# Every load into weight slots 1, 3, 5 and 7 is issued by GpSimd instead of SyncE

## The chip, the cores and the metric

The kernel runs on all 8 NeuronCores of one Trainium2 chip. Each core computes 64 of the 512 positions of the output from its own window of the input; the cores don't talk to each other, and every core reads all weights for itself. The metric is the device time of the slowest core in microseconds, lower is better. A core has five engines with instruction streams of their own: TensorE (PE), VectorE (DVE), ScalarE (ACT), GpSimd (POOL) and SyncE (SP, which here issues transfers only). Transfers run on 16 DMA engines per core, whichever engine issues them.

## The reference

One layer of a streaming encoder, in float32. Cut to what matters:

```python
mod = silu(c) @ ada_w + ada_b                       # six rows of modulation: shift, scale, gate, twice
h = rms_norm(x, norm_mix_g) * (1 + sc1) + sh1
z = h @ w_in + b_in                                 # x_rnn, g_rnn, x_pool, g_br
xr = causal_dwconv(x_rnn, conv_w, conv_b)
ya = rg_lru(xr, lru_wa, lru_ba, lru_wx, lru_bx, lru_lambda) * gelu(g_rnn)   # 8 heads of 256
yb = multiscale_pool(x_pool, pool_w, pool_b, pool_scale)
merged = gate_a * (ya @ proj_a) + gate_b * (yb @ proj_b)
x = x + gt1 * (merged @ w_out)
h = rms_norm(x, norm_ffn_g) * (1 + sc2) + sh2
u_act, u_lin = split(causal_dwconv(h @ w_up, ffn_conv_w, ffn_conv_b))
x = x + gt2 * ((silu(u_act) * u_lin) @ w_down)
out = rms_norm(x, final_g)
```

SEQ is 512, D 2048, D_FF 5632. The weights are some 368 MB, read once by each core.

## The kernel before

**Units and slots.** All weights come in units of 1 MB (128 partitions x 2048 float32; `w_lru` units are half of that). `stream()` writes the order of the 349 units by hand: 12 blocks of the modulation matrix (`ada`, 8 units each), mixed with the units of the eight recurrent heads (`x`, two per head, and `g`, the gate weights of a head, from `w_lru`); then the chunks `gr`, `xp`, `pw`, `gb`, `ga`, `pb`, `pa`, `wo`, and eleven groups of `ua`, `ul` and `dn` (12 units a group). `slots()` gives each unit a slot of `raw`. Up to unit 123, `ada` units take turns in slots 0 to 6 (and 10 in the first four blocks), `x` and first `gr` units in 7, 8 and 9, and each `g` unit goes to slot 10. From unit 124 on all units take turns in slots 0 to 8, nine in a row.

**What a unit goes through.** An `ada` unit is used from `raw` by PE (`unit_sum`, line 593) or by DVE (`mac_row`, lines 1149 and 1152). A `dn` unit is used by PE (`down`, line 717). Each other unit is split into a high part, which ACT writes (`high`, line 840, into `w_hi`), and a low part, which DVE writes over the raw data (`weight_low`, line 1138, `w_lo`), and PE multiplies with both (lines 568 to 570 and 574 to 576).

**Who issues.** SyncE's program walks through the units in the order of the stream. `used(before)` names the semaphore that says when the unit that was in this slot before has been used: `pe_summed`, `mac` or `unit_done`. So SyncE waits, for each unit, until its slot is free, and issues one transfer; a later unit whose slot is free already stands behind that wait. The input `x` (four quarters `xT`), parameters, gate biases and `x_own` are issued by the same program in between.

**GpSimd** writes a few constants at the start, then waits for the last `h_lo` tile and writes the three zero columns ahead of `z` (line 547), and at the end scales the output by the last gain (line 553).

Of the kernel before, what the change touches and what calls it, by code (L numbers as in the profile page):

```python
# [34 lines left out]
NT, FT = D // P, D_FF // P  # L35
# [11 lines left out]
HALF = AC // P  # L47


SLOTS = 13  # L50
LATE_HI = 9
G_SLOT = LATE_HI + 1
# [152 lines left out]
def build(nc):  # L205
    def dram(name, shape, kind="ExternalInput"):
# [8 lines left out]
    w_of = {  # L215
        "ada": dram("ada_w", [len(BLOCKS), AQ, P, UNIT]),
        "x": dram("w_x", [HEADS, 2, P, UNIT]),
        "g": dram("w_lru", [HEADS, 1, P, UNIT // 2]),
        "gr": dram("w_gr", [NQ, 4, P, UNIT]),
        "xp": dram("w_xp", [NQ // 2, 4, P, UNIT]),  # L220
        "pw": dram("w_pool", [1, 1, P, UNIT]),
        "ga": dram("w_ga", [NQ, 4, P, UNIT]),
        "gb": dram("w_gb", [NQ, 4, P, UNIT]),
# [10 lines left out]
    units = stream()  # L234
    raw_at, hi_at = slots()
# [11 lines left out]
    with ctx:  # L247
# [13 lines left out]
        raw, _ = at("raw", [P, LATE_HI + 2, UNIT], F32, 0)  # L261
        w_lo, _ = at("w_lo", [P, LATE_HI + 2, UNIT], F32R, 0)
# [4 lines left out]
        hi_f, _ = at("hi_f", [P, NT, WIN], F32, o)  # L267
        h_lo, o3 = at("h_lo", [P, NT, WIN], F32R, o2)
        lo_f, _ = at("lo_f", [P, NT, WIN], F32, o2)
# [17 lines left out]
        PAD = TAPS - 1  # L287
        xr_hi, after_rows = at("xr_hi", [P, 2, WIN], F32R, o3)
        rows, _ = at("rows", [P, 2, MC], F32, o3)
# [136 lines left out]
        def used(key):  # L426

            name, a, b = key
            if name == "ada":
                return (pe_summed, pe_units.index((a, b)) + 1) if on_pe(a, b) else (mac, macs_before(a, b + 1))  # L430
            return unit_done, w_at[key] + 1

        def loaded(key, j=0):

            return (last_half_in, 16) if j else (raw_in[raw_at[key][0]], 16 * raw_at[key][1])
# [11 lines left out]
        def halves(key):  # L447

            n, parts = w_of[key[0]].shape[3], 2 if key == w_keys[-1] else 1
            return [slice(j * n // parts, (j + 1) * n // parts) for j in range(parts)]  # L450
# [45 lines left out]
        @block.sync  # L496
        def _(sp):
            def load(key):
                slot, _, before = raw_at[key]
                if before:  # L500
                    sp.wait_ge(*used(before))
                for j, half in enumerate(halves(key)):
                    sp.dma_start(raw[:, slot, half], w_of[key[0]][key[1], key[2], :, half]).then_inc(loaded(key, j)[0], 16)

            sp.dma_start(par[:], params).then_inc(params_in, 16)
            for q in range(NQ):
                qs = slice(q * QT, (q + 1) * QT)
                load(units[q])
                sp.dma_start(xT[:, qs], x_t[q]).then_inc(x_in[q], 16)
            sp.dma_start(const[:], consts).then_inc(consts_in, 16)  # L510
            for key in units[NQ:]:
                load(key)
                if key == ("gr", 2, 0):

                    sp.wait_ge(unit_done, w_at[("x", HEADS - 1, 1)] + 1)
                if key in (("gr", 3, 0), ("gr", 3, 2), ("gb", 0, 1), ("gb", 0, 3)):
                    n = (("gr", 3, 0), ("gr", 3, 2), ("gb", 0, 1), ("gb", 0, 3)).index(key)
                    sp.dma_start(gate_b_in[:, 4 * n:4 * n + 4], gate_bias[:, 4 * n:4 * n + 4]).then_inc(bias_in[n], 16)
                if key == ("gb", 0, 0):

                    sp.wait_ge(rec_kept, HEADS)
                    sp.dma_start(par_ffn[:], params_ffn).then_inc(ffn_in, 16)
                if key == ("gb", 1, 0):

                    sp.wait_ge(pooled_lo_made, len(WINDOWS))
                    sp.dma_start(x_own[:], x_own_t).then_inc(x_own_in, 16)
            for n in range(0, NQ, 2):
                sp.wait_ge(out_made, n + 1)
                sp.dma_start(out_t[:, n * QT:(n + 1) * QT], out_sb[:, n * QT:(n + 1) * QT]).then_inc(out_done, 16)
            sp.wait_ge(out_done, 16 * NQ)  # L530


        @block.gpsimd
        def _(pool):
            pool.memset(ones[:], 1.0).then_inc(const_ready, 1)
            pool.memset(token[:], 1.0).then_inc(token_set, 1)
            pool.memset(eps[:], EPS).then_inc(eps_set, 1)
            pool.memset(ident[:], 0.0).then_inc(const_ready, 1)
            pool.wait_ge(const_ready, 2)
            pool.affine_select(out=ident[:], in_=ident[:], compare_op=ALU.not_equal, fill=1.0, base=0,  # L540
                               pattern=[[-1, P]], channel_multiplier=1).then_inc(const_ready, 1)
            pool.wait_ge(const_ready, 3)
            pool.tensor_tensor(both[:], ident[:, 0:OWN], ident[:, OWN:], ALU.add).then_inc(const_ready, 1)


            pool.wait_ge(h_lo_ready, NT)
            pool.memset(z[:, :, 0:PAD], 0.0).then_inc(pads_ready, 1)

            for n in range(NQ):

                ts = slice(QT * n, QT * (n + 1))
                pool.wait_ge(x3_made, n + 1)
                pool.tensor_tensor(out_sb[:, ts], x2[:, ts, EXT - OWN:], over(col("g_out", QT * n, QT), OWN), ALU.mult
                                   ).then_inc(out_gained, 1)
# [562 lines left out]
        def _(v):  # L1117
# [15 lines left out]
            def weight_low(key):  # L1133
                if key[0] == "dn":
                    return
                full, hi, lo = split_of(key)
                v.wait_ge(hi_made, split_at[key] + 1)
                v.tensor_tensor(lo, full, hi.bitcast(F32), ALU.subtract).then_inc(lo_made, 1)  # L1138
# [310 lines left out]
            for t in range(NT // 2, NT, 2):  # L1449
                h_low(t)  # L1450
                h_low(t + 1)
                mac_row(*rows_left.pop(0))
                if t == NT - 4:
                    weight_low(("x", 1, 1))
            for h in range(HEADS):
                ada, keys = ada_of(h), period_keys(h)
                if h:
                    macs(*ada[0])
                mask_edges(h)
                if h:  # L1460
                    macs(*ada[1])
                convolve(h)
                if h:
                    weight_low(keys[0])
                    lru_input(h - 1)
                macs(*ada[3])
                xr_low(h)
                weight_low(keys[1])
                if h:
                    lru_var(h - 1)  # L1470
                    modulation(EARLY + h - 1)
                macs(*ada[5])
                weight_low(keys[2])
                if h:
                    lru_rooted(h - 1)
                macs(*ada[6])
                if h:
                    lru_scan(h - 1)
# [136 lines left out]
```

## Time and profile before

| | |
|---|---|
| time, median of 3 runs | 1121.34 us (1117.04 to 1139.36) |
| span of the profiled execution, slowest core | 1127.6 us (the cores: 1121.6 to 1127.6) |
| PE busy | 979.2 us, 87% |
| DVE busy | 809.7 us, 72% |
| ACT busy | 597.9 us, 53% |
| POOL busy | 3.8 us |
| moved by DMA | 369.38 MB, mean 328 GB/s |

Of the profiled execution the page gives the span alone, from the first to the last instruction of the slowest core. It is 6.3 us above the median of the runs, and within their spread. "DMA share" below is the mean busy share of the core's 16 DMA engines.

### The profile page before, as it was taken

What the parts mean: (1) busy time and instruction counts of PE and PEld (TensorE: products, weight loads), DVE (VectorE), ACT (ScalarE), POOL (GpSimd) and SP (SyncE); (2) the same over time, 40 slices, a digit from 0 to 9 for tenths busy, and PEclk for the clock granted to TensorE, in tenths of its full rate; (3) what the DMA queues carried; (4) which work ended last, traced back from release to release, by engine and by line L of the source; (5) the groups of instructions that cost most, each with busy time, mean ns of one, the idle gap of its engine ahead of it and who ended that gap; (6) DMA issues with size and microseconds to landing.
All of it is one profiled execution on the core that took longest, in us unless ns stands there. A gap on an engine that the chain in (4) does not pass through costs nothing.

```text
span 1127.6 us, 11058 instructions; the slowest of 8 cores (1121.6 to 1127.6 us)
## 1 busy us (share of the span) xinstructions
PE 979.2 (87%) x4312; PEld 571.0 (51%) x4312; DVE 809.7 (72%) x848; ACT 597.9 (53%) x542; POOL 3.8 (0%) x15
## 2 busy tenths in 40 slices
PE   4649689999999677999999989999898889888987
PEld 1106367777777344565555545554354335444553
DVE  2456388898898858987888877796667566656673
ACT  2132345656556658866666666674445433544452
POOL 0000000000000000000000000000000000000000
PEclk9758699999999898989999999999998889888989
DMA  9999999999999979999999999999999999999994
GB/s 287 334 337 336 334 336 284 338 333 339 336 333 330 333 259 331 331 331 334 339 340 337 337 339 336 339 338 331 337 347 333 336 343 338 336 339 342 330 336 174
DMA packets 53280, 369.38 MB, mean 328 GB/s; under 512 B 5836, under 2 KB 7788, under 8 KB 9196
## 3 DMA queue, kind: packets, MB, share of 16 engines
q1 hardware_dynamic: 52940, 368.41, 97.1%
q8 instruction: 34, 0.56, 0.2%
q10 hardware_dynamic: 288, 0.26, 0.1%
q14 instruction: 18, 0.15, 0.0%
HBM read 368.12 MB, written 0.52 MB: 327 GB/s over the span
## 4 chain that ended last, share of the span: by engine, by line
DMA 26%; PE 21%; DVE 8%; ACT 5%; issue 2%; DVEq 0%; ACTq 0%
DMA raw<-w_ua 15%; PE ps L568 7%; PE ps L570 6%; PE ps L569 6%; DVE w_lo L1138 6%; ACT w_hi L840 4%; DMA raw<-w_gb 4%; DMA raw<-w_wo 2%; DMA raw<-w_ga 2%; DMA raw<-w_pa 2%; DMA raw<-w_dn 2%; PE ps L717 1%; PE ps L733 0%; ACT L960 0%; PE ps L736 0%
## 5 line engine op out<-in xcount | busy, mean ns | idle before, releaser
L1138 DVE TENSOR_TENSOR w_lo<-raw,w_hi 128x2048 fp32r<-128x2048 f32 (+1 forms) x209 | 467.9, 2248 | 133.8 <-ACT w_hi L840 133.2
L840 ACT ACTIVATE w_hi<-raw 128x2048 fp32r<-128x2048 f32 (+1 forms) x209 | 391.7, 1881 | 254.9 <-DMA raw<-w_ua 92.7
L569 PE MATMUL ps<-w_hi,h_hi 128*67 128x512 f32 (+2 forms) x704 | 286.6, 407 | 0.0
L570 PE MATMUL ps<-w_lo,h_hi 128*67 128x512 f32 (+2 forms) x704 | 286.5, 407 | 0.0
L568 PE MATMUL ps<-w_hi,h_hi 128*67 128x512 f32 (+1 forms) x480 | 199.1, 415 | 52.9 <-DVE w_lo L1138 52.5
L1152 DVE SCALAR_TENSOR_TENSOR acc<-raw,cact,acc 128x1024 f32<-128x1024 f32 x92 | 118.0, 1283 | 63.8 <-DMA raw<-ada_w 62.1
L570 PEld LDWEIGHTS ps<-w_lo,h_hi 128*67 128x67 f32 (+2 forms) x704 | 100.8, 143 | 70.4 <-issue 9.2
L569 PEld LDWEIGHTS ps<-w_hi,h_hi 128*67 128x67 f32 (+2 forms) x704 | 101.4, 144 | 61.7 <-issue 7.3
L568 PEld LDWEIGHTS ps<-w_hi,h_hi 128*67 128x67 f32 (+1 forms) x480 | 68.8, 143 | 115.6 <-DVE w_lo L1138 72.9
L568 PE MATMUL ps<-w_hi,h_lo 128*66 128x512 f32 (+1 forms) x224 | 92.6, 413 | 24.0 <-DVE w_lo L1138 24.0
L574 PE MATMUL ps<-h_hi,w_lo 128*128 128x512 f32 x256 | 104.4, 408 | 7.9 <-DVE h_lo L1131 4.8
L575 PE MATMUL ps<-h_hi,w_hi 128*128 128x512 f32 x256 | 101.4, 396 | 0.0
L576 PE MATMUL ps<-h_lo,w_hi 128*128 128x512 f32 x256 | 101.3, 396 | 0.0
L593 PE MATMUL ps<-raw,cact 128*32 128x512 f32 x352 | 54.7, 708 | 31.6 <-DMA raw<-ada_w 27.4
L717 PE MATMUL ps<-raw,uf 128*64 128x512 f32 x352 | 80.8, 599 | 0.7 <-DMA raw<-w_dn 0.7
L574 PEld LDWEIGHTS ps<-h_hi,w_lo 128*128 128x128 f32 x256 | 49.1, 192 | 32.7 <-issue 12.6
L568 PEld LDWEIGHTS ps<-w_hi,h_lo 128*66 128x66 f32 (+1 forms) x224 | 32.1, 143 | 52.3 <-DVE w_lo L1138 30.7
L576 PEld LDWEIGHTS ps<-h_lo,w_hi 128*128 128x128 f32 x256 | 49.0, 192 | 10.8
L575 PEld LDWEIGHTS ps<-h_hi,w_hi 128*128 128x128 f32 x256 | 49.2, 192 | 9.6
L846 ACT ACTIVATE sums<-ps 128x512 f32<-128x512 f32 x12 | 7.1, 593 | 84.5 <-PE ps L601 84.5
L717 PEld LDWEIGHTS ps<-raw,uf 128*64 128x64 f32 x352 | 23.1, 136 | 44.0 <-issue 39.9
L593 PEld LDWEIGHTS ps<-raw,cact 128*32 128x32 f32 x352 | 8.0, 116 | 57.4 <-DMA raw<-ada_w 39.5
(166 smaller groups left out, 775.9 us busy)
## 6 DMA issues: line engine op xcount, KB each, us to landing
raw<-ada_w SPq DMA_DIRECT2D x96, 1024.0 KB, 19.6
raw<-w_ua SPq DMA_DIRECT2D x44, 1024.0 KB, 19.7
raw<-w_ul SPq DMA_DIRECT2D x44, 1024.0 KB, 21.2
raw<-w_dn SPq DMA_DIRECT2D x43, 1024.0 KB, 18.8
raw<-w_x SPq DMA_DIRECT2D x16, 1024.0 KB, 18.2
raw<-w_gr SPq DMA_DIRECT2D x16, 1024.0 KB, 13.5
raw<-w_gb SPq DMA_DIRECT2D x16, 1024.0 KB, 19.8
raw<-w_ga SPq DMA_DIRECT2D x16, 1024.0 KB, 20.1
```

Of the source, the lines that this page charges most:

```text
L568: pe.matmul(out, a_lo, b_hi, start=start, stop=False)
L569: pe.matmul(out, a_hi, b_hi, start=False, stop=False)
L570: return pe.matmul(out, a_hi, b_lo, start=False, stop=stop)
L574: pe.matmul(out, w_l, b_hi, start=start, stop=False)
L575: pe.matmul(out, w_h, b_hi, start=False, stop=False)
L576: return pe.matmul(out, w_h, b_lo, start=False, stop=stop)
L593: mm = pe.matmul(ps[j * TILE:(j + 1) * TILE, ada_bank(i)], small["cact"][:, t:t + 1].broadcast_to([P, TILE]), w[:, j * MC:(j + 1) * MC], s ...
L717: mm = pe.matmul(ps[half, DOWN_BANK + n], uf[:, g % 2, t], down_weights(key, t), start=g == 0 and t < 2, stop=g == GROUPS - 1 and t >= QT - 2)
L840: act.activation(hi, full, ACT.Copy).then_inc(hi_made, 1)
L846: act.activation(sums[:], ps[:, ada_bank(i)], ACT.Copy).then_inc(sums_kept, 1)
L1138: v.tensor_tensor(lo, full, hi.bitcast(F32), ALU.subtract).then_inc(lo_made, 1)
L1152: v.scalar_tensor_tensor(s, w, c, s, ALU.mult, ALU.add).then_inc(mac, 1)
```

## The change

Loads whose slot is 1, 3, 5 or 7 are left out of SyncE's program. GpSimd gets a loop of its own over the same units, in the same order, with the same waits for the slot and the same landing semaphores, right after its constants. 146 of the 349 units have such a slot: 46 of the first 124, and 100 of the last 225. All other transfers stay on SyncE in the order they had. GpSimd would reach the zero columns of `z` late now, so that memset moves to DVE, behind its last `h_lo` tile.

```diff
+POOL_SLOTS = (1, 3, 5, 7)
...
         @block.sync
             def load(key):
                 slot, _, before = raw_at[key]
+                if slot in POOL_SLOTS:
+                    return
                 if before:
                     sp.wait_ge(*used(before))
...
         @block.gpsimd
-            pool.wait_ge(h_lo_ready, NT)
-            pool.memset(z[:, :, 0:PAD], 0.0).then_inc(pads_ready, 1)
+            for key in units:
+                slot, _, before = raw_at[key]
+                if slot not in POOL_SLOTS:
+                    continue
+                if before:
+                    pool.wait_ge(*used(before))
+                for j, half in enumerate(halves(key)):
+                    pool.dma_start(raw[:, slot, half], w_of[key[0]][key[1], key[2], :, half]).then_inc(loaded(key, j)[0], 16)
...
         @block.vector
+            v.wait_ge(h_lo_ready, NT)
+            v.memset(z[:, :, 0:PAD], 0.0).then_inc(pads_ready, 1)
             for h in range(HEADS):
```

**First place: SyncE around the gate weights of the second head** (unit 50, the second `w_lru` row of the program; `ada_w` are modulation units, `w_x` units of a head, and the bracket is the semaphore waited for). Before, on SP:

```order
L503 DMA raw<-w_lru 128x1024 [waits unit_done]
L503 DMA raw<-ada_w 128x2048 [waits pe_summed]
L503 DMA raw<-ada_w 128x2048 [waits mac]
L503 DMA raw<-w_x 128x2048 [waits unit_done]
L503 DMA raw<-ada_w 128x2048 [waits mac]
L503 DMA raw<-ada_w 128x2048 [waits pe_summed]
L503 DMA raw<-ada_w 128x2048 [waits mac] x2
L503 DMA raw<-w_x 128x2048 [waits unit_done]
```

After, on SP:

```order
L506 DMA raw<-w_lru 128x1024 [waits unit_done]
L506 DMA raw<-ada_w 128x2048 [waits mac]
L506 DMA raw<-ada_w 128x2048 [waits pe_summed]
L506 DMA raw<-ada_w 128x2048 [waits mac]
L506 DMA raw<-w_x 128x2048 [waits unit_done]
```

And on POOL, in the same stretch of the stream:

```order
L556 DMA raw<-ada_w 128x2048 [waits mac]
L556 DMA raw<-ada_w 128x2048 [waits pe_summed]
L556 DMA raw<-w_x 128x2048 [waits unit_done]
L556 DMA raw<-ada_w 128x2048 [waits mac] x4
L556 DMA raw<-ada_w 128x2048 [waits pe_summed]
L556 DMA raw<-w_x 128x2048 [waits unit_done]
```

Of the seven loads that stood behind the wait for the `w_lru` slot ahead of the next `w_x` of slot 8, four (units 51, 53, 54 and 56) are now on POOL, which has no `w_lru` rows.

**Second place: the end of the heads, where the `gr` and `xp` chunks begin** (units 123 to 135). Before, on SP:

```order
L503 DMA raw<-w_gr 128x2048 [waits unit_done]
L503 DMA raw<-w_gr 128x2048 [waits mac]
L503 DMA raw<-w_gr 128x2048 [waits pe_summed]
L503 DMA raw<-w_gr 128x2048 [waits unit_done] x2
L503 DMA raw<-w_xp 128x2048 [waits mac]
L503 DMA raw<-w_xp 128x2048 [waits pe_summed]
L503 DMA raw<-w_xp 128x2048 [waits mac] x2
L503 DMA raw<-w_xp 128x2048 [waits pe_summed]
L503 DMA raw<-w_xp 128x2048 [waits unit_done] x3
```

After, on SP:

```order
L506 DMA raw<-w_gr 128x2048 [waits unit_done]
L506 DMA raw<-w_gr 128x2048 [waits pe_summed]
L506 DMA raw<-w_gr 128x2048 [waits unit_done]
L506 DMA raw<-w_xp 128x2048 [waits mac] x2
L506 DMA raw<-w_xp 128x2048 [waits pe_summed]
L506 DMA raw<-w_xp 128x2048 [waits unit_done]
```

And on POOL:

```order
L556 DMA raw<-ada_w 128x2048 [waits pe_summed]
L556 DMA raw<-w_gr 128x2048 [waits mac]
L556 DMA raw<-w_gr 128x2048 [waits unit_done]
L556 DMA raw<-w_xp 128x2048 [waits pe_summed]
L556 DMA raw<-w_xp 128x2048 [waits mac]
L556 DMA raw<-w_xp 128x2048 [waits unit_done] x2
```

Two `w_xp` loads (slots 1 and 3) no longer stand behind the wait for the fourth `w_gr` unit of its chunk (slot 8).

## Rows read from the trace of the kernel before

**Rows 1.** The page: span, engines, DMA share by slices, queues

```profile
span 1127.6 us, 11058 instructions; the slowest of 8 cores (1121.6 to 1127.6 us)
PE 979.2 (87%) x4312; PEld 571.0 (51%) x4312; DVE 809.7 (72%) x848; ACT 597.9 (53%) x542; POOL 3.8 (0%) x15
...
DMA  9999999999999979999999999999999999999994
...
q1 hardware_dynamic: 52940, 368.41, 97.1%
q8 instruction: 34, 0.56, 0.2%
```

**Rows 2.** Table of stretches: from:to us, PE, PEld, DVE, ACT, POOL, clock, DMA share, GB/s

```profile
170.00:180.00 10.00, 10.00 (x49) 6.82 (x48) 9.01 (x13) 5.38 (x9) 0.00 (x0) 1.00 0.75 223
400.00:410.00 10.00, 6.61 (x29) 3.23 (x30) 8.06 (x7) 5.82 (x4) 0.00 (x0) 0.93 0.72 251
410.00:420.00 10.00, 10.00 (x49) 5.08 (x47) 2.25 (x1) 6.38 (x11) 0.00 (x0) 0.90 0.63 197
1110.00:1120.00 10.00, 9.49 (x57) 5.10 (x56) 2.29 (x11) 3.11 (x6) 1.23 (x2) 1.00 0.16 66
...
190.00:370.00 180.00, 178.39 (x851) 129.66 (x850) 155.15 (x149) 106.50 (x122) 0.00 (x0) 1.00 1.00 335
...
800.00:1100.00 300.00, 261.01 (x1096) 135.57 (x1094) 193.06 (x237) 136.04 (x89) 0.00 (x0) 0.91 1.00 338
```

**Rows 3.** Timeline of SP's issues, 155 to 190 us

```profile
157.35 3.53 SPq L503 DMA_DIRECT2D raw<-ada_w  x2
173.12 0.33 SPq L503 DMA_DIRECT2D raw<-w_lru  x1
...
176.01 2.30 SPq L503 DMA_DIRECT2D raw<-ada_w  x4
```

**Rows 4.** Timeline of SP's issues, from 395 us and from 385 us

```profile
403.93 8.08 SPq L503 DMA_DIRECT2D raw<-w_gr  x2
...
412.05 7.64 SPq L503 DMA_DIRECT2D raw<-w_xp  x7
```

**Rows 5.** Timeline of ACT and DVE, 400 to 428 us

```profile
402.99 1.91 ACT L840 ACTIVATE w_hi<-raw 128x2048 fp32r<-128x2048 f32 x1 [8.62 <-DMA raw<-w_gr]
...
424.20 2.29 DVE L1138 TENSOR_TENSOR w_lo<-raw,w_hi 128x2048 fp32r<-128x2048 f32 x1 [11.95 <-ACT w_hi L840]
```

**Rows 6.** Transfers issued from 430 to 470 us

```profile
DMA to landing us min/median/max: 11.5/13.1/16.3
```

**Rows 7.** Waits of ACT, 205 to 370 us: total, times, longest

```profile
ACT w_hi L840 <- DMA raw<-w_x: 28.1, 9, 4.5
```

**Rows 8.** SP's waits over the whole span, the largest

```profile
SPq L503 <- PE ps L570: 558.2, 181, 12.2
```

**Rows 9.** The chain that ended last, two of its links

```profile
864.53 19.57 DMA raw<-w_ua
...
901.98 20.04 DMA raw<-w_ua
```

**Rows 10.** DMA issues by line: count, KB each, us to landing

```profile
raw<-w_ua SPq DMA_DIRECT2D x44, 1024.0 KB, 19.7
```

**Rows 11.** Timeline of PE near the start

```profile
31.82 3.70 PE L757 MATMUL ps<-lo_f,ones 128*128 128x512 f32 x8 [0.82 <-ACT lo_f L1017]
...
35.46 2.78 PE L593 MATMUL ps<-raw,cact 128*32 128x512 f32 x24
```

**Rows 12.** Timeline of DVE near the start

```profile
8.06 0.75 DVE L1149 TENSOR_SCALAR acc<-raw,cact 128x1024 f32<-128x1024 f32 x1 [3.43 <-DMA raw<-ada_w]
8.85 1.28 DVE L1152 SCALAR_TENSOR_TENSOR acc<-raw,cact,acc 128x1024 f32<-128x1024 f32 x1
```

**Rows 13.** Timeline of POOL around 148 us

```profile
148.43 0.10 POOL L547 MEMSET z<- 128x6 f32 x1 [146.35 <-DVE h_lo L1131]
```

**Rows 14.** Timeline of PE near the end

```profile
1110.62 1.94 PE L717 MATMUL ps<-raw,uf 128*64 128x512 f32 x8 [0.51 <-DMA raw<-w_dn]
```

## The prediction

> **What bounds the kernel now.** I read the page first. PE is busy 87% of the span, but the DMA row shows a 9 in all slices but two and the last, and SyncE's transfers fill 97.1% of the 16 engines' span [rows 1]. Is that the bound, or only a full queue? Three views agree. The table of stretches has a DMA share of 1.00 at 335 and 338 GB/s over 190 to 370 and 800 to 1100 us [rows 2]. The chain of waits goes through a load of `w_ua` once in each FFN group: from 864.53 to 901.98 is 37.45 us for 12 units, 3.12 us a unit, which is 1.049 MB at 336 GB/s [rows 9]. And a load takes 19.7 us from issue to landing [rows 10], so 19.7 / 3.12 = 6.3 of the nine slots are in flight and 2.7 are in use. SyncE waits for PE 558 us in all [rows 8], but those are waits for a slot behind a deep queue, and they cost nothing. The kernel is bound by bytes; the other engines have little slack, not none.
>
> So time can come only from stretches in which the DMA engines idle. There are three. From 170 to 180 us the share is 0.75, 2.5 us idle. From 400 to 420 it is 0.72 and 0.63, 2.8 + 3.7 = 6.5 us. And from 1110 on, 0.16, the transfers are over and the last products run [rows 2]. The first two have one shape: SyncE stands 12 us before one slot, and when it comes free the loads behind it go out with hardly a wait. At 173.12 it issues `w_lru`, and by 178.3 the seven loads behind it [rows 3]. At 412.05 seven `w_xp` go out in 7.64 us [rows 4]. Their slots had been free for a while; the order of the queue held them.
>
> **The change, part by part.** *Issuing.* 146 issues leave SyncE. One takes 0.33 us there, up to 2.30 / 4 = 0.58 in a burst [rows 3]. SyncE waits far longer than it issues, so this gives 0 us. On GpSimd the cost of an issue is not in this trace. From below it is 0 (a wait is all it has in between), from the nearest row 0.33 to 0.58 us. What counts is the budget: four of nine slots are GpSimd's, nine units take 9 x 3.12 = 28.1 us, so it has 7.0 us for each load, and nothing else is queued on it between its constants and the last scaling. Anywhere up to some 5 us an issue is hidden by SyncE's half of the queue. I take 0.
>
> *The first gap.* From 160.9 to 173.12 SyncE waits for the `w_lru` slot. Units 51, 53, 54 and 56 go to GpSimd. All of them were issued within 5 us of 173.12 in the old program without a wait worth the name, so their slots were free by then, and at least two will be issued ahead of it. Two loads are 6.2 us of transfer against 2.5 us idle: the gap closes. Of that I count 2 us as gained. ACT waits for `w_x` nine times, 28.1 us in all, from 205 to 370 us [rows 7]; the stage behind the gap is waiting for DMA, and takes what comes earlier.
>
> *The second gap.* Until 412.05 SyncE waits for slot 8. `w_xp` of slots 1 and 3 move to GpSimd, behind its own `w_gr` of slot 7, which went at 403.93 us even in the old order [rows 4]. Two loads more at 404 are 6.2 us of transfer against 6.5 us idle. But what follows does not wait for these bytes. ACT gets its first `w_gr` after 8.62 us of waiting at 402.99, then goes through the last head's decay, and DVE idles 11.95 us until 424.20 for ACT [rows 5]; the units that land in between stand in their slots. From 430 to 470 us a load lands 13.1 us after its issue, not 19.7 [rows 6], so only 4 slots are in flight and 5 are held by the compute engines. If the transfers are 6 us ahead there, they find the slots taken and wait. How much survives depends on whether PE, DVE and ACT catch up before about 600 us. Bounds 0 and 6.2 us; I take 3, the middle, as neither end has a row of its own.
>
> *The start.* Both queues are filled at once now. The fourth quarter of `x` had four `ada` loads ahead of it; now it has two on SyncE and shares the engines with three of GpSimd's, one load more, so its squares and the sum on PE come 3.1 us later. PE takes its first `ada` unit at 35.46 us, behind that sum [rows 11], and only then do its slots come free: 38.6 instead. Issued by then are 9 units of `ada` and 4 of `x`, 13 x 3.12 = 40.6 us of transfer. The queue holds out 2 us longer than the delay: 0 us. Past those 2 us each further one would cost itself.
>
> *The zero columns.* The memset takes 0.10 us [rows 13], now on DVE, and its wait is for DVE's own last tile. Behind it stands the convolution of the first head, at a time when transfers are 20 us deep: 0, at most 0.2 us.
>
> *The tail.* The last product but two waits for its load until 1110.62 [rows 14]; the last four units lie in slots 1, 2, 3 and 4. If GpSimd's queue runs ahead, SyncE's two still land last, one unit apart as before, and the rest is PE, ACT and DVE. 0, at worst one load later, 3.1 us.
>
> *Two queues on one set of engines.* They share HBM and the 16 engines, and I expect the same 336 GB/s in total. Which of two queues is served first decides only which unit comes early: in 28.1 us both get their nine units through as long as neither is empty while the other is blocked. The stage rates of the trace, 335 and 338 GB/s, differ by 1%, so I allow 1% each way, 11 us, without taking either.
>
> The sum: 2 + 3 = 5 us less. The profiled execution's span would go from 1127.6 to 1122.6; against the median, 1121.3 - 5 = 1116 us. A difference under about 2%, 22 us, is at the edge of what measuring this kernel can tell from none.
>
> Here the Trainium skill speaks against the change. "DMA: Bandwidth & Descriptors", section "Issuing engines are not separate DMA queues", says that transfers from SP, ACT and GpSimd run on the same 16 engines and interleave, and that issuing from several saves only the sequencer's time. By that alone the time stays 1121. My 5 us rest on something else, the waits in SyncE's order.
>
> **A port that DVE could hold.** DVE has two forms on 128x1024 float32: one input takes 0.75 us, two take 1.28 [rows 12]. The first is the fast form, and only 12 such start a block of `ada`: 9 us in all. Nearly all of DVE's 809.7 us are the slow form. Even if every op held GpSimd up until its end, a 2.29 us op [rows 5] fits in the 7.0 us budget three times. So I put 0 on it. "SBUF — State Buffer", section on the doors into the memory, warns that GpSimd can't write its descriptors while DVE runs a two-port mode, and that a wait lasts until that op ends. By the page it would be these 12 ops; no row here shows such a wait.
>
> **Rivals.** *No gain at all*, 1121 us: the compute chain at 403 to 424 us swallows the second gap, the first is lost likewise. For it: PE at 178.4 of 180 us in the heads [rows 2], 13.1 us of latency behind the second gap. Against: ACT does wait for DMA in the heads.
>
> *Slower by order*, about 1138 us. While SyncE stands before a `w_lru` slot, GpSimd fills the engines with loads that are needed later; then `w_lru`, the next `ada` and the `w_x` of SyncE share with these and land one load, 3.1 us, later. The wait of ACT for `w_x` would grow by it in each of seven heads: 22 us, less the 5. For it: those 28.1 us of waits. Against: what GpSimd loads early needn't be loaded later, so a loss must show as idle DMA, and the share there is 1.00 with none to spare or lose unless slots run out. It decides from the point where the delay repeats instead of happening once.
>
> *Slower by the byte*, about 1150 us: a GpSimd load keeps the engines busy longer than SyncE's. From 22 / 146 = 0.15 us a load on it counts as slower; I price it at 0.2 us, 29 us. The nearest rows for another kind of queue: q1 takes 97.1% for 368.41 MB, 0.26% a MB, the instruction queue 0.2% for 0.56 MB, 0.36% a MB [rows 1]. That rounded row would give +35% on 146 units, 160 us; it is a queue of small fetches, and I keep it as the far end only.
>
> *Much faster*, below 1099: two streams move more than one. The best of the rows is 338 GB/s at a share of 1.00, and nothing in it shows room; 2.5% more would give 1093.
>
> *The change doesn't do what it says*: excluded, GpSimd's program has the 146 loads ahead of its last scaling.
>
> **How the numbers follow.** Forecast, 1108 to 1120: 0.45. No gain, 1120 to 1126: 0.20. Slower by order, 1126 to 1145: 0.13. Slower by the byte, 1135 to 1190: 0.13. Faster than the gaps allow, below 1108: 0.09. For 8 in 10 the range runs from 1103 to 1146: it leaves out most of the last and the upper part of the byte case. Within it lie the 1% bounds. Faster by over 2% (under 1099): 0.06. Slower by over 2% (over 1144): 0.15. Within: 0.79.
>
> **What would show it.** Right: a share near 1.00 from 170 to 180, above 0.8 from 400 to 420, POOL waits like SP's, `w_ua` landing under 20 us for GpSimd's and about 20 for SyncE's, the FFN link of the chain still 37.4 us. Wrong: a group over 38 us at a share of 1.00 (the byte case); new idle slices between 190 and 370 us (the order case); PE's first `ada` unit later than 41 us. The forecast falls if GpSimd needs 7 us or more for a load.

## The result and the profile after

The changed kernel takes 1153.41 us, the median of 5 runs (1146.42 to 1154.87), against 1121.34 before (also five, 1117.04 to 1139.36). The ratio is 1.0285, with a 95% interval of 1.024 to 1.0331. It is slower; 1116 had been forecast. Comparisons here leave disturbed executions out, so a ratio need not be that of the medians beside it. The profiled execution is the shortest of the five (1146.42 us), and its span is 17.0 us above that of before: the traces show about half of what the medians differ by.

The page after, the span, four engines' sums and the transfers [rows 1]:

```profile
span 1144.6 us, 11058 instructions; the slowest of 8 cores (1123.2 to 1144.6 us)
...
PE 990.2 (87%) x4312; PEld 583.2 (51%) x4312; DVE 805.5 (70%) x849; ACT 591.0 (52%) x542; POOL 80.9 (7%) x160
...
DMA  9999999799979969999999999999999999999994
...
q1 hardware_dynamic: 31916, 215.31, 56.0%
q0 software_dynamic: 21024, 153.10, 39.2%
```

Two things stand out. Two slices that were full are not (the eighth and the twelfth), and the fifteenth, the only one but the last below 9 before, went from 7 to 6. All lie in the first two fifths of the span. And the cores, within 6.0 us of each other before, lie 21.4 us apart; the time is that of the slowest. The per-byte price is the same on both queues: 56.0% / 215.31 MB and 39.2% / 153.10 MB are both 0.26% a MB, as in [rows 1].

The table of stretches after, same columns as [rows 2]:

```profile
170.00:180.00 10.00, 8.44 (x32) 6.30 (x34) 9.86 (x11) 3.22 (x4) 2.11 (x4) 0.71 0.94 265
210.00:220.00 10.00, 10.00 (x50) 6.75 (x47) 8.98 (x10) 5.72 (x7) 0.53 (x1) 1.00 0.28 79
190.00:370.00 180.00, 174.43 (x807) 127.17 (x806) 142.70 (x139) 100.52 (x116) 10.55 (x20) 0.96 0.89 298
400.00:410.00 10.00, 4.62 (x11) 2.09 (x9) 1.88 (x3) 5.91 (x7) 0.00 (x0) 0.67 0.99 342
410.00:420.00 10.00, 5.37 (x19) 3.10 (x20) 9.63 (x9) 4.73 (x4) 0.00 (x0) 0.57 0.89 339
420.00:430.00 10.00, 9.16 (x44) 5.26 (x43) 9.93 (x8) 3.97 (x4) 1.58 (x3) 1.00 0.07 29
420.00:545.00 125.00, 111.00 (x508) 68.11 (x507) 103.48 (x93) 93.23 (x97) 8.99 (x17) 0.95 0.92 311
800.00:1100.00 300.00, 263.83 (x1106) 134.97 (x1105) 192.97 (x234) 133.97 (x89) 23.26 (x44) 0.94 1.00 339
```

The first gap is closed: 0.94 instead of 0.75 on this core, 0.94 or more on all eight. The second is not. From 400 to 420 us this core has 0.99 and 0.89 instead of 0.72 and 0.63, but only because it is late: the gap now lies at 420 to 430 us, with a share of 0.07. These two rows take it in as a whole, before and after:

```profile
380.00:450.00 70.00, 50.24 (x201) 28.38 (x202) 51.92 (x41) 46.72 (x50) 0.00 (x0) 0.83 0.91 301
380.00:450.00 70.00, 48.97 (x213) 28.26 (x212) 49.19 (x42) 41.59 (x45) 3.69 (x7) 0.83 0.84 291
```

The eight cores had 0.91 to 0.97 there before and have 0.83 to 0.88 now: on average 10 us of idle engines instead of 4. GpSimd's issues on this core show what stood in the way:

```profile
393.25 0.53 POOL L556 DMA_DIRECT2D raw<-w_gr  x1 [1.76 <-DVE acc L1161]
427.46 0.53 POOL L556 DMA_DIRECT2D raw<-w_gr  x1 [33.69 <-PE ps L579]
427.98 1.06 POOL L556 DMA_DIRECT2D raw<-w_xp  x2
```

The two `w_xp` loads that should have gone early stood behind GpSimd's own `w_gr` of slot 7, whose slot came free at 427 us and not at 404.

The last stage is what it was (1.00 at 339 GB/s). Most of the loss is in the recurrent heads: from 190 to 370 us the DMA share fell from 1.00 to 0.89, 0.11 x 180 = 20 us of idle engines. Over 200 to 370 us the eight cores had 0.99 to 1.00 before and have 0.89 to 0.96 now.

Not all of this core's 20 us is due to late loads. It and core 5 had a granted TensorE clock of 0.81 from 150 to 200 us (0.71 at 170 to 180), where the other six had 1.00 but for two stretches of 0.83. At 210 to 220 us PE is busy throughout and the DMA engines are idle for 7 us (share 0.28), while GpSimd waits until 217.25 us for PE to free a slot: there PE is what is behind. Over 200 to 370 us the clock is 0.97 to 0.99 on the eight cores and was 1.00 before; on this core it fell to 0.70 at 300 to 310 us, after PE had been busy for only 6.24 of the 10 us from 290 on.

How long a load takes from issue to landing, by the queue it is on (count, KB each, median us) [rows 10]:

```profile
raw<-ada_w SPq DMA_DIRECT2D x57, 1024.0 KB, 22.1
raw<-ada_w POOLq DMA_DIRECT2D x39, 1024.0 KB, 13.9
...
raw<-w_ua SPq DMA_DIRECT2D x23, 1024.0 KB, 16.0
raw<-w_ua POOLq DMA_DIRECT2D x21, 1024.0 KB, 11.7
```

The same matrix takes 22.1 us on SyncE's queue and 13.9 on GpSimd's. Does anybody wait for it? The loads issued from 200 to 370 us, SyncE's first:

```profile
  ACT w_hi L849: 35.6, 6
  DVE acc L1161: 22.2, 6
...
DMA to landing us min/median/max: 4.2/17.1/30.2
```

and GpSimd's, with the first line of its waits for slots:

```profile
  PE ps L602: 69.2, 6
...
DMA to landing us min/median/max: 6.3/12.3/18.2
```

For GpSimd's loads the list of those who waited is empty. All waiting is for SyncE's. The table of waits, 205 to 370 us (total, times, longest), shows what became of [rows 7]:

```profile
ACT w_hi L849 <- DMA raw<-w_x: 24.3, 4, 9.9
DVE acc L1161 <- DMA raw<-ada_w: 22.2, 6, 9.8
```

ACT's sum for `w_x` is no larger than the 28.1 us of before, but it comes in 4 pieces of up to 9.9 us instead of 9 of up to 4.5. One such piece with its effect, 290 to 325 us. POOL's timeline (start, duration, in brackets the idle time before it):

```profile
282.59 0.53 POOL L556 DMA_DIRECT2D raw<-ada_w  x1 [7.12 <-DVE acc L1161]
310.45 0.53 POOL L556 DMA_DIRECT2D raw<-ada_w  x1 [27.33 <-PE ps L602]
```

and the transfers of that stretch, in 40 slices and by queue:

```profile
DMA  9999899989999999999999951047990000999400
...
q1 hardware_dynamic: 993, 6.75, 55.0%
q0 software_dynamic: 357, 2.53, 20.3%
```

DVE stands 9.8 us for one late `ada` unit of SyncE's. GpSimd's slots are full of units that landed early and that nobody has come to, so it stands 27 us before the next slot and its queue is at 20.3% and the engines run dry. Before, one queue was served in the order of need.

Where the time is lost can be followed in the landings. All eight cores of the profiled execution, "landed" meaning that this unit and all before it are there, mean in us (latest core in brackets), worked out from the landing times of the two traces:

| landed | before | after | change of the mean |
|---|---|---|---|
| unit 60 | 211.4 (213) | 210.0 (212) | -1.4 |
| unit 118 | 385.4 (387) | 397.3 (408) | +11.9 |
| unit 140 | 457.3 (462) | 468.4 (482) | +11.1 |
| unit 205 | 667.3 (672) | 679.1 (691) | +11.8 |
| last instruction | 1124.6 (1128) | 1133.6 (1145) | +9.0 |

The 1.4 us at unit 60 show nothing by themselves: a second trace of the kernel before (number 13 below) has this unit at 207.1 us, 4.3 earlier. Between units 60 and 118, five heads, the change takes 13.3 us more on average and 22 on the slowest core. Part of that is order alone. By count, in whatever order they land, the mean core has its 119th load 5.9 us later than before and its 141st 11.1 us later, so some 5 us of engine time are lost behind unit 118, at the second gap. Little of it comes back. The cores were 4 us apart at unit 118 before and are 20 apart now.

### The profile page after: what moved, and what is told of

It is laid out like the page before. It is cut to its first block, busy times and chain, and to the rows that moved or that the text cites. A ratio compares the mean times of both kernels' runs of the same rounds, so it can differ in the third digit from the quotient of the medians.

```text
span 1144.6 us, 11058 instructions; the slowest of 8 cores (1123.2 to 1144.6 us)
## 1 busy us (share of the span) xinstructions
PE 990.2 (87%) x4312; PEld 583.2 (51%) x4312; DVE 805.5 (70%) x849; ACT 591.0 (52%) x542; POOL 80.9 (7%) x160
## 3 DMA queue, kind: packets, MB, share of 16 engines
q1 hardware_dynamic: 31916, 215.31, 56.0%
q0 software_dynamic: 21024, 153.10, 39.2%
## 4 chain that ended last, share of the span: by engine, by line
PE 41%; DMA 35%; DVE 15%; ACT 5%; issue 3%; SPq 0%; DVEq 0%; ACTq 0%
DMA raw<-ada_w 11%; DVE w_lo L1147 9%; PE ps L577 8%; PE ps L578 8%; PE ps L579 8%; DMA raw<-w_ua 7%; DMA raw<-w_ul 5%; PE ps L583 4%; ACT w_hi L849 4%; PE ps L585 4%; PE ps L584 4%; DMA raw<-w_x 2%; DMA xT<-x_t 2%; PE ps L726 2%; DMA raw<-w_pa 2%
## 5 line engine op out<-in xcount | busy, mean ns | idle before, releaser
L849 ACT ACTIVATE w_hi<-raw 128x2048 fp32r<-128x2048 f32 (+1 forms) x209 | 386.5, 1877 | 224.8 <-DMA raw<-w_ua 69.7
L583 PE MATMUL ps<-h_hi,w_lo 128*128 128x512 f32 x256 | 109.5, 428 | 14.7 <-DVE w_lo L1147 9.3
L584 PE MATMUL ps<-h_hi,w_hi 128*128 128x512 f32 x256 | 106.4, 416 | 0.0
L585 PE MATMUL ps<-h_lo,w_hi 128*128 128x512 f32 x256 | 106.1, 415 | 0.0
L583 PEld LDWEIGHTS ps<-h_hi,w_lo 128*128 128x128 f32 x256 | 52.4, 205 | 40.9 <-DVE w_lo L1147 17.2
L585 PEld LDWEIGHTS ps<-h_lo,w_hi 128*128 128x128 f32 x256 | 52.4, 205 | 11.4
L584 PEld LDWEIGHTS ps<-h_hi,w_hi 128*128 128x128 f32 x256 | 52.6, 206 | 10.2
L1297 DVE TENSOR_TENSOR shift_b<-tap_sum,ps 128x4 f32<-128x4 f32 x22 | 3.4, 156 | 59.3 <-PE ps L745 59.3
## 6 DMA issues: line engine op xcount, KB each, us to landing
raw<-ada_w SPq DMA_DIRECT2D x57, 1024.0 KB, 22.1
raw<-ada_w POOLq DMA_DIRECT2D x39, 1024.0 KB, 13.9
```

Of the source, the lines that this page charges most:

```text
L583: pe.matmul(out, w_l, b_hi, start=start, stop=False)
L584: pe.matmul(out, w_h, b_hi, start=False, stop=False)
L585: return pe.matmul(out, w_h, b_lo, start=False, stop=stop)
L849: act.activation(hi, full, ACT.Copy).then_inc(hi_made, 1)
```

## The experiments

Runs 1 to 8, 12, 15 and 16 are the changed kernel with another rule for who issues, `on_pool(key, slot, u)` (u is the unit's place in the stream), in place of `slot in POOL_SLOTS`, and with landing semaphores of their own for GpSimd's loads; the memset of the zero columns stays on DVE, which in run 1 gets one more wait, for its constants. Runs 1 to 4 shared a chip, and so did 5 to 8, 9 to 12 and 13 to 16.

**1. Every load on GpSimd** (is it the price of its loads?)

```
+def on_pool(key, slot, u):
+    return True
```

> All 349 weight loads are issued by GpSimd, in the order of the stream; SyncE keeps the quarters of x, the tables and the outputs. If the loss of the changed kernel came from the order in which two queues let units through, one queue restores the order and the time is about that of before, 1115 to 1128 us. If a load issued by GpSimd costs the DMA engines or GpSimd itself more, (1153 - 1121) / 146 = 0.22 us each, 349 of them cost 76 us: about 1197.

1119.7 us against 1118.29, ratio 1.0017 [0.9987, 1.0047]. Its page:

```profile
PE 1000.4 (90%) x4312; PEld 586.7 (52%) x4312; DVE 807.6 (72%) x849; ACT 596.5 (53%) x542; POOL 189.1 (17%) x364
...
DMA  9999999999999979989999999999999999999995
...
q0 software_dynamic: 50400, 361.78, 95.1%
```

349 loads instead of 146, 0.53 us of GpSimd each, and no loss that can be told. With that the rival "slower by the byte" is out, and so are GpSimd's issues, its waits for DVE and the moved memset. The Trainium skill warns in "SBUF — State Buffer", section "SBUF: two separate sides", that GpSimd's descriptor writes stand behind two-port modes of DVE. If that happens here, it is hidden even with all 349.

**2 and 3. The change in one part of the stream only**

```
+    return u >= 124 and slot in (1, 3, 5, 7)     # 2: 100 loads
+    return u < 124 and slot in (1, 3, 5, 7)      # 3: 46 loads
```

> GpSimd issues slots 1, 3, 5 and 7 from unit 124 on alone, 100 loads. Order theory: the loss lies in the heads, so this is 1117 to 1130 us, with the FFN groups at 37.4 us as before. Cost by the load: 100 x 0.22 = 22 us, about 1143.

> GpSimd issues slots 1, 3, 5 and 7 up to unit 123 alone, 46 loads. Order theory: nearly the whole loss, 1142 to 1156 us. Cost by the load: 46 x 0.22 = 10 us, about 1131.

Late only: 1126.56 us, 1.0067 [1.0037, 1.0098]. Early only: 1.0120 [1.0041, 1.0200], shortest run 1130.96. Its heads (core 5):

```profile
200.00:370.00 170.00, 163.07 (x763) 118.50 (x763) 138.51 (x136) 97.66 (x114) 10.38 (x20) 0.98 0.95 311
```

Early only was expected at 1142 to 1156 us, a miss. The loss in the heads does come with the early loads: units 60 to 118 take 185.9 us in run 3 and 174.5 in run 2. But the late ones aren't free: 1.0067 is clear of 1, and the mean core needs 16.2 us from its last landing to its end, against 11.6 in run 1 and 12.0 in run 3. By the times alone the two can't be ranked (their intervals overlap). They add up to 1.9%; the changed kernel wasn't run on this chip, and on another it lost 2.0% (number 9).

**4. Every second unit, whatever its slot**

```
+    return u % 2 == 1
```

> GpSimd issues every second unit of the stream, 174 loads, so the two queues carry the same bytes in every stretch, and neighbours of the stream go out side by side. Order theory in the form that the engines serve both queues evenly while SyncE has 62% of the bytes in the heads: most of the loss goes, 1118 to 1135 us. Order theory in the form that any split hurts the heads: 1140 to 1160. Cost by the load: 174 x 0.22 = 38 us, about 1159.

1126.13 us, 1.0085 [1.0049, 1.0122]. More loads on GpSimd than in the change (174), and a third of the loss, as the first of its two expectations by order had it. `ada_w` lands after 17.8 us on SyncE and 18.3 on GpSimd. How many are moved isn't what costs; which ones, is.

**5 and 6. Only what fills the two gaps**

```
+    return key[0] == "g"                          # 5: the eight w_lru loads
+    return key[0] == "g" or u in (126, 127)       # 6
```

> Only the eight w_lru loads (slot 10) are issued by GpSimd, all others by SyncE in the old order, so SyncE no longer stands some 12 us a head before slot 10. If that hold was worth what the first gap showed, 2 to 3 us less than before (1118), with a DMA share near 1.00 from 170 to 180 us. If the heads are held by PE's own pace of 32.72 us a head, no change, 1117 to 1120, even though the gap closes. If loads that GpSimd issues early always push SyncE's behind, 2 to 5 us slower.

> As the run before, and units 126 and 127 (w_gr in slots 7 and 8, for which SyncE stood until 412 us) by GpSimd too, so the w_xp loads behind them go out as their slots come free. If the idle transfers from 400 to 420 us were on the path, 3 to 6 us less than before: 1112 to 1116. If the compute chain behind them takes it all, 1117 to 1120.

1134.74 us against 1137.76, 0.9962 [0.992, 1.0004], and 1138.95, 0.9919 [0.9842, 0.9995]. The ratio of 6 rests on two executions, 1134.31 and 1119.70 us, of eleven. In 5 the share at 170 to 180 is 0.99 or more, in 6 that of 400 to 420 is 0.95 to 0.99 as well. But in 6 the second gap has only moved: over 380 to 450 us its cores have 0.91 to 0.97, as before. So the first gap can be closed without a loss; what that gains isn't clear of zero in 5. One thing of this chip bears on 5 to 8: cores 6 and 7 have the lowest clock (0.864 and 0.857 in 5) and end last, at 1132.3 and 1135.1 us with the others at 1115.7 at most. What the other six lose can hide behind them. In this trace these two have a DMA share of 0.89 and 0.90 in the heads at a clock of 0.89; the other six have 1.00 at 1.00:

```profile
200.00:370.00 170.00, 170.00 (x746) 124.53 (x745) 132.74 (x129) 98.64 (x114) 2.64 (x5) 0.89 0.89 306
```

PE is busy all the time in this row (core 6): with 746 matmuls in 170 us instead of the 812 of 13, at a clock of 0.89, it holds the slots, and the transfers run dry without a late load to wait for.

**7. Half of the bytes of the heads on each queue, by slots**

```
+    return u < 124 and slot in (0, 2, 4, 6, 7)
```

> Up to unit 123 GpSimd issues slots 0, 2, 4, 6 and 7, later units all by SyncE. In a head GpSimd then has 49% of the bytes, where slots 1, 3, 5 and 7 gave it 40%. If the loss in the heads comes from an even service of an uneven split, it goes: 1117 to 1125 us, and the DMA share from 200 to 370 us is 0.98 or more. If any late x unit on SyncE does it (two thirds of them are still there), 1128 to 1136 like slots 1, 3, 5 and 7 up to unit 123.

Median 1135.6 against 1137.76, without a ratio, and cores 6 and 7 end it again. The heads of the trace speak more clearly: their share is 0.93 to 0.98, and units 60 to 118 take 188.7 us (183 and 186 on cores 2 and 3, which kept their clock), no better than in the change. Equal halves of the bytes don't help when `ada` units are dealt out by slot. That spoke against my first theory, in which the uneven split, 60 to 40 in the heads, was the cause.

**8. Only the slots of `w_x`**

```
+    return u < 124 and slot in (7, 8, 9)
```

> Up to unit 123 GpSimd issues the 16 x units and the first four w_gr alone (slots 7, 8 and 9), SyncE all ada and w_lru. Split theory: GpSimd has 19% of the bytes but at most three slots, so it can run ahead by little; SyncE's ada units are late by at most a load each: 1118 to 1126. If it is the late x units that cost, all of the loss goes and the time is at or under that of before, 1114 to 1119. If any uneven split costs in proportion to its unevenness, this is worse than slots 1, 3, 5 and 7: over 1135.

1143.94 us, 1.0038 [1.0001, 1.0076], about what the expectation had for loads that are late by one at most. The share is 0.97 to 1.00 in the heads, but 0.55 to 0.70 at 170 to 180: SyncE's `ada` loads still stand behind `w_lru` there, and the `w_x` loads ahead of it are gone.

**9 to 11. The changed kernel again, and the same split with the old order of issue**

```
 (SyncE's loop, in 10 alone; GpSimd's likewise, in 10 and 11)
-    if slot in POOL_SLOTS:
-        return
     if before:
         sp.wait_ge(*used(before))
+    if slot in POOL_SLOTS:
+        return
```

> The changed kernel once more, as the yardstick for the two orders beside it on this chip. Expected 1.028 times the kernel before, within 0.5% (the first comparison gave 1.0285), and a DMA share of 0.88 to 0.96 between 200 and 370 us.

> The same split of the loads over the two queues (slots 1, 3, 5, 7 on GpSimd), but each engine also waits for the slots of the other's loads, so that the 349 loads are issued in the order of the kernel before. If the loss comes from GpSimd running ahead of SyncE in issue order, it is gone: 1.000 to 1.005, share 0.98 or more from 200 to 370 us, and the two old gaps (170 to 180, 400 to 420 us) are back. If it comes from the even service of two queues of unequal length, whatever the order in which they are filled, most of it stays: 1.015 to 1.028, and a load of ada lands over 20 us after its issue on SyncE and under 15 us on GpSimd. If neither, but something of the split kernel as such (its longer GpSimd program, its extra waits), 1.028 with a share as in the changed kernel.

> As the one before, but only GpSimd is held to the old order; SyncE may run ahead of GpSimd. If GpSimd's early loads are the harm: as with both held, 1.000 to 1.005. If SyncE running ahead also matters: in between, about 1.01. Even service of unequal queues: 1.015 to 1.028.

On this chip (cores 0 to 3 at a clock of 0.85) there is no interval, so medians: 1130.99 before; 1153.43 changed, 1.020, where 1.028 within 0.5% had been expected; 1147.48 both in order, 1.015. With GpSimd alone held the median is 1153.74, but four of the seven runs lie at 1146.87 to 1153.74, the shortest as in 10. Cores 4 to 7 kept a clock above 0.9 nearly always. The slowest of these four takes 1117.0 us before, 1138.8 changed, 1135.2 with both in order, 1133.7 with GpSimd alone held (medians of such executions). GpSimd running ahead in *issue* is thus a sixth to a quarter of the loss, 4 to 6 of 22 us: most stays when next to no load is issued out of turn (in the trace of 10 none by more than 3.6 us). In 10 `ada_w` lands after 20.5 us on SyncE and 16.0 on GpSimd; over 20 and under 15 had been expected.

**12. Number 6 in more rounds**

> The version that measured 0.9919 [0.9842, 0.9995] once, with the eight loads of w_lru and units 126 and 127 alone on GpSimd, in more rounds. If the gaps at 170 and 400 us are worth what the first run said: 0.990 to 0.996. If that was the spread of a disturbed chip: 0.997 to 1.002.

1129.37 against 1130.99, lowest 1127.86 against 1129.79: 0.2% less, and on cores 4 to 7 alone 1114.2 against 1117.0. That is in the range of the second expectation, by which the 0.8% of the first time was spread. It beats the changed kernel by 2%; against the kernel before it costs nothing, and whether it gains isn't settled. Its second gap moved too: 0.98 to 1.00 from 400 to 420 us, 0.44 to 1.00 from 440 to 450.

**13 to 16. Two queues in one order, split in three ways** (13 is the kernel before, 14 is number 10 again)

```
+    return u // 16 % 2 == 1      # 15: 16 units in a row on each queue
+    return u % 2 == 1            # 16: turn by turn
 (both with the waits of 10, so that the old order of issue is kept)
```

> The kernel before once more, for a trace on the same chip as the three beside it: ratio 1.000 within 0.3%, all loads land in the order of their issue.

> Slots 1, 3, 5 and 7 on GpSimd, both engines held to the old order of issue, once more. The first time it gave 1147.5 us against 1131.0, 1.015; the same is expected within 0.5%. GpSimd's loads land about 2 us ahead of their place in the order, SyncE's about 1 us behind it.

> All loads in the old order of issue, 16 units in a row on SyncE, the next 16 on GpSimd, and so on: half of the loads is on each queue, but for most of the time the transfers in flight belong to one queue. If loss comes from both queues being served at once, it shrinks to the stretches after a change of queue, some 6 of 16 units, and is 1.000 to 1.006. If it comes from having two kinds of loads or the double lists of waits, it stays at 1.012 to 1.018.

> Every second unit on GpSimd, all in the old order of issue: two queues of equal length that share the engines all the time. If the unequal split matters beyond the order of issue, this is clearly below 1.015, about 1.003 to 1.006, and loads land at most one place out of order. If any sharing costs the same, 1.012 to 1.018. Without the order of issue the same split gave 1.0085.

| kernel | time, before 1119.46 | ratio |
|---|---|---|
| 13 before | 1118.64 | 0.9991 [0.9968, 1.0013] |
| 14 slots, in order | 1139.15 | 1.0185 [1.0155, 1.0215] |
| 15 blocks of 16, in order | 1150.95 | 1.0301 [1.0263, 1.0340] |
| 16 turn by turn, in order | 1132.90 | 1.0128 [1.0108, 1.0148] |

Number 15 was a miss: 1.000 to 1.006 was expected, as the queues share the engines for only part of the time. It is the worst of all, and its trace shows how. At a change of queue (unit 79 is the last on SyncE, 80 the first on GpSimd) units 76 to 79 are issued by 259.3 us, all ahead of 80, which goes out at 269.2. They land in the order 76, 77, 80, 78, 81, 79, and 79 at 289.9. The transfers from 269 to 290 us on core 0 by queue, the old one first:

```profile
q1 hardware_dynamic: 553, 4.00, 52.9%
q0 software_dynamic: 439, 3.19, 44.5%
```

and DVE behind it:

```profile
289.94 0.75 DVE L1169 TENSOR_SCALAR acc<-raw,cact 128x1024 f32<-128x1024 f32 x1 [5.66 <-DMA raw<-ada_w]
```

The engines give nearly half of their time to a queue whose first load was issued 10 us later; the older loads wait for it. The Trainium skill's page "DMA: Bandwidth & Descriptors", section "Queues, rings and completion order", has this as a rule: each engine takes packets from the queues that have work in turn. The trace agrees, with 52.9% to 44.5%.

The heads of the four, 200 to 370 us (13 on core 3, 14 on core 2, 15 on core 5, 16 on core 1; the slowest of each):

```profile
200.00:370.00 170.00, 170.00 (x812) 123.76 (x812) 147.74 (x144) 102.84 (x119) 0.00 (x0) 1.00 0.98 330
```
```profile
200.00:370.00 170.00, 162.59 (x773) 117.71 (x773) 147.19 (x142) 100.08 (x115) 10.92 (x20) 1.00 0.96 325
```
```profile
200.00:370.00 170.00, 158.44 (x743) 114.02 (x742) 140.08 (x136) 92.46 (x109) 11.90 (x22) 0.97 0.89 301
```
```profile
200.00:370.00 170.00, 166.46 (x792) 121.56 (x791) 141.44 (x139) 101.25 (x117) 15.29 (x28) 1.00 0.99 329
```

The second number in each is PE's busy time: 170.00 of 170 with one queue, 166.46, 162.59, 158.44 with two.

**All of them on one scale.** For units 50 to 117 of the profiled executions, I took each unit's landing time less the time at which it would have landed had the same landings come in the order of the stream. The largest of these (mean over eight cores) is how far the stream is out of order; beside it the time from unit 60 to unit 118:

| kernel | largest lag, us | units 60 to 118, us |
|---|---|---|
| before; again (13) | 0.0; 0.0 | 174.0; 173.8 |
| 1 all on GpSimd | 0.0 | 175.1 |
| 2 late only (one queue here) | 0.0 | 174.5 |
| 12, which is 6 again | 4.4 | 171.9 |
| 8 `w_x` slots | 4.7 | 180.4 |
| 16 turn by turn, in order | 5.8 | 178.3 |
| 5 `w_lru` loads; 6 with two `w_gr` | 6.8; 7.8 | 176.3; 176.8 |
| 14 slots, in order; 10; 11 | 6.8; 6.9; 7.0 | 180.6; 180.4; 180.7 |
| 4 turn by turn, free | 7.6 | 178.2 |
| 9 the changed kernel again | 9.9 | 185.1 |
| 15 blocks of 16 | 10.2 | 186.1 |
| 3 early only | 10.2 | 185.9 |
| the changed kernel | 10.5 | 187.3 |
| 7 half of the slots | 10.7 | 188.7 |

One queue, whichever engine feeds it: no lag and 174 to 175 us. Lags of 5 to 8 us: 178 to 181. Lags of 10: 185 to 189. It isn't a law to the last microsecond (4 has a larger lag than 8 and loses less), and numbers 5, 6 and 12 stand outside it: there the late ones are `w_lru` loads whose slot comes free late.

The granted clock is in these times too. From 150 to 200 us it was about 0.8 on cores 4 and 5 of the changed kernel, on cores 2 and 3 of 13, on cores 6 and 7 of 5, on four cores of 6 and on six of 7 and 8. With one queue, in 13, that cost some 3 us (177 and 176 us, the others 171 to 176). Without such cores the changed kernel takes 180 to 189 us, 8 takes 175 and 176, and 5 takes 170 to 173. So 8 shows less of a loss than the table says, and the order of the others stands: 3, 9, 14 and 15 have no core of this kind.

## Why the prediction was wrong

*What bounds it* held: bytes, with small slack on the other engines. (The DMA row before has one slice below 9 besides the last, and not two: at 170 to 180 us the gap doesn't show in it.) The last stage confirms the 3.12 us a unit. In the chain after, the two links

```profile
851.40 23.30 DMA raw<-w_ua
...
893.55 18.99 DMA raw<-w_ua
```

end at 874.70 and 912.54, 37.84 us apart; those of [rows 9] end at 884.10 and 922.02, 37.92 apart.

*Issuing, 0 us*: right. GpSimd waits for slots as SyncE did in [rows 8],

```profile
POOL raw L556 <- PE ps L579: 598.5, 81, 33.7
```

and its issues are hidden in that. One takes 0.53 us on GpSimd, within the 0.33 to 0.58 of the bounds, against a budget of 7.0.

*The first gap, 2 us*: right. From the 41st to the 61st landing the mean core takes 59.6 us (59.4 to 59.8 in 3, 4 and 9) against 63.6 before, and 61.3 to 61.4 in 1, 2 and 13, which have one queue there.

*The second gap, 3 us*: wrong, also in sign. The step took it that GpSimd's `w_gr` of slot 7 goes at 404 us as in the old order, with two `w_xp` loads behind it. On the core shown it went at 427.46 us, after 33.69 us of waiting for its slot, so GpSimd's own queue held the `w_xp` loads, and the gap grew from 4 to 10 us on average. The sign "above 0.8 from 400 to 420" fails on seven of eight cores (0.45 to 0.73). The total from unit 118 to the end, 736.3 us against 739.2, proves no gain: 13, the kernel before, takes 734.6. And 6 and 12, which do issue these loads early, only move the idle time to 430 to 450 us; that is the lower bound of the prediction, 0.

*The start, 0 us*: right. PE's first `ada` products came 2 us later than the 38.6 of the forecast, just inside the 41 named as the limit:

```profile
40.76 4.50 PE L602 MATMUL ps<-raw,cact 128*32 128x512 f32 x40
```

By the 21st landing nothing of it is left: 86.0 us on average against 86.9 before and 85.1 in 13.

*The tail, 0, at worst one load*: the worst case came. The mean core needs 15.3 us from its last landing to its end, against 12.1 before: 3.2 more, and 3.1 was the price named.

*Zero columns and DVE's port, 0*: right, by experiment 1, which has both with all 349 loads.

*Two queues on one set of engines*: this step failed, and it cost the most. "Which of two queues is served first decides only which unit comes early: in 28.1 us both get their nine units through as long as neither is empty while the other is blocked." The total rate was right (339 GB/s where both are full), but the condition didn't hold: between 283 and 310 us GpSimd was blocked, its queue ran empty, and then the engines ran dry. But a unit that comes early makes another come late, by up to 10.5 us, and I put no price on that. The cushion I relied on, 6.3 slots in flight, is one of *loads in order*: it covers the time from issue to landing of a queue, not a load that three others overtake. And in the heads there was no cushion on the other side either. [rows 2] showed it, and I used it only against the second gap: PE busy for 178.39 of 180 us. Where both PE and DMA stand at 1.00, there is nothing in which a wait of either could be made up. A sum from [rows 2] would have had a term for each needed unit that is late by more than the present wait. The granted clock was lower too, 0.97 to 0.99 from 200 to 370 us instead of 1.00. It is not the whole, for in 14 the clock is 0.99 or 1.00 on every core and the heads are still 7 us longer.

*The rivals*. "Slower by order" was the mechanism, with 0.13, and the sign it named (new idle slices between 190 and 370 us) is what the page shows. Its price, one load late in each head, gave 1138, up to 1145 at most. The lag turned out to be over three loads at worst (10.5 / 3.12), and irregular instead of once a head, and the cores came apart, which no term held. Against it I had argued that what GpSimd loads early needn't be loaded later, so a loss must show as idle DMA, with the slots running out as the condition. That condition was met: GpSimd stood 27 us before a full slot. The rule it was also tied to, that it happens while SyncE stands before `w_lru`, was too narrow: experiments 10 and 14 take that running ahead away and keep three quarters or more, and two thirds, of the loss. "Slower by the byte", 1150, gave nearly the right time by a mechanism that experiment 1 rules out: luck. "No gain" was right on the second gap and wrong on the first. The range ended at 1146.

*The page that spoke against the change*, the Trainium skill's "DMA: Bandwidth & Descriptors", would have had the time stay at 1121 by "Issuing engines are not separate DMA queues": the transfers of all issuers interleave on the same 16 engines. The measured 1153 decides against that number. But interleaving is exactly what costs here; I read the sentence for the rate alone, and didn't ask what interleaving does to the order.

*What stays open*. Why the cores drift apart: in the changed kernel and in 9, 10, 11, 14 and 15 neighbouring cores (0 and 1, 2 and 3, and so on) differ by 9 to 14 us on average, against 3 before, and which of the two is late changes from run to run. Two queues alone don't do it: in 2 and 4 it is 2.5 and 3.0 us, in 16 and 3 it is 6 and 7. I didn't test it. Why slot 7 comes free so late at the second gap wasn't followed further. The size of the loss is open between the 2.85% of the first comparison and the 2.0% of number 9. That PE's and DVE's waits for late units are what costs between units 60 and 118 is argued from the traces of the changed kernel and of 15, not summed over all engines; how much of it is the lower clock that goes with these waits wasn't separated.

## What to carry to other kernels

A prefetch queue is also an order. Before loads are dealt out to two issuing engines, ask how far a load can be overtaken by later ones of the other queue (here over 10 us, three loads), and whether the consumers have that much slack; the total rate doesn't tell. If a head-of-line wait is the problem, move the blocked load and its like alone (here the eight `w_lru`: no loss, and 0.2 to 0.4% less that isn't clear of noise), and keep the main stream on one queue, on either engine. And the second queue has head-of-line waits of its own: look at what stands first in it. When a gap seems closed in a fixed window, look whether it has moved.

## What the hardware did that I had not expected

- GpSimd can feed the whole stream: 349 loads, 95.1% of the engines' span on its queue, 0.53 us of GpSimd for each, at 1.0017 of the time.
- The engines split about evenly between the queues even if one has loads that are 10 us older: 52.9% to 44.5%.
- With the stream split by slots the cores came apart: 21.4 us between the fastest and the slowest instead of 6.0. Since the time is the slowest core's, this is 8 of the 17 us by which the profiled spans differ (the mean core is 9.0 later, the slowest 17.0).
